# Four scheduling edits in a three-layer transformer kernel: when weight blocks are converted, how rows of a norm are interleaved, and where a rotation stands among scans

### What is the reference?

```
x = x + even_mixer(rmsnorm(x, g_even)) ;  x = x + mlp(rmsnorm(x, g_mlp0))
x = x + odd_mixer(rmsnorm(x, g_odd))   ;  x = x + mlp(rmsnorm(x, g_mlp1))
x = second_block(rmsnorm(x, g_final), p)
mlp(h)        = relu(h @ w1)**2 @ w2
rmsnorm(x, g) = x * rsqrt(mean(x*x) + eps) * g
recurrence:  h[t] = a[t]*h[t-1] + b[t], once forward and once backward, summed
rope(q):     q*cos + rotated(q)*sin
```

### What was edited?

Four edits, none of which changes what is computed:

1. `eout_row` and `oout_row` on ACT: the third block of `up0` (block 21) is prepared ahead of row 0 of the norm, formerly ahead of row 2. In the odd layer the second block of `up1` (110) is prepared ahead of row 0, formerly row 1, and the third (111) ahead of row 3, formerly row 4.
2. `norm` on DVE: `ahead` is 0 for `eout` and `oout_b`, formerly 1, so row m is added, split and summed before row m+1 is taken in.
3. `beside_last` on ACT: the `prepare` of one block ahead of the exponentials in steps 1 to 12 of the last layer is gone. The `prepare` in `between_last`, behind the copies, takes its work over.
4. DVE in the odd layer: `lru_scan(1)` and `lru_sum(0)` stand ahead of evictions that they followed, and `rotate(6, ...)` stands ahead of `lru_scan(3)`.

```diff
             def eout_row(m):
-                prepare(SUB0["eout"] // SUBS + (3 if m < 2 else 4 if m < 6 else 5))
+                prepare(SUB0["eout"] // SUBS + (4 if m < 6 else 5))
                 act.wait_ge(z_ready, TILE0["eout"] + m + 1)
...
             def oout_row(m):
-                prepare(SUB0["oout_b"] // SUBS + (3 if m < 1 else 4 if m < 4 else 5))
+                prepare(SUB0["oout_b"] // SUBS + (4 if m < 3 else 5))
                 act.wait_ge(z_ready, TILE0["oout_b"] + m + 1)
...
             def beside_last(step):
                 if step >= 1:
                     for name in Z_DONE[step - 1]:
                         after_zin(name)
-                if 1 <= step <= DILATED // 2:
-                    prepare(min(block0 + Z_BLOCKS[step - 1] + RING - 1, prepared[0]))
...
             def norm(name, gain, ready=None, taken_from=None, before_spread=None):
 
-                ahead = {"down0": 2, "down1": 2, "eout": 1, "oout_b": 1}.get(taken_from, 0)
+                ahead = 2 if taken_from and taken_from.startswith("down") else 0
...
             scaled("oin_b", 1, z1(OIN[10]))
             lru_scan(0)
+            lru_scan(1)
             scaled("oin_b", 2, z1(OIN[11]))
+            lru_sum(0)
             scaled("mq", 0, mla["qr"][0], 1)
             scaled("mq", 1, mla["qn"][0], 1)
-            lru_scan(1)
-            lru_sum(0)
             lru_scan(2)
+            rotate(6, mla["qr"][0], P, 3, (tmp[:, 2, :], tmp[:, 3, :]))
             lru_scan(3)
             TTn(decay_tmp(1), decay_tmp(1), states(5), ALU.add).then_inc(part_scanned, 1)
             dve.wait_ge(part_scanned, 1)
-            rotate(6, mla["qr"][0], P, 3, (tmp[:, 2, :], tmp[:, 3, :]))
```

### What did one profiled run look like?

The page is one execution under the profiler, slowest core; times in us unless marked ns, Lnnn a source line. Parts: engine busy times, 40 slices in busy tenths (PEclk is TensorE's granted clock), DMA queues, the critical chain, the costliest instruction groups (busy, mean ns, idle before and its releaser), DMA issues.

```text
span 1542.4 us, 20388 instructions
## 1 busy us (share of the span) xinstructions
PE 1460.9 (95%) x7122; PEld 1145.5 (74%) x7122; DVE 785.9 (51%) x1405; ACT 612.9 (40%) x1110; POOL 569.3 (37%) x236
## 2 busy tenths in 40 slices
PE   6988999999999999889999999999989999899996
PEld 5656878888888887446778888888867777566785
DVE  6884542223444678794542223444566346566434
ACT  5443432232222437664432232222343344554432
POOL 3222354444444354111354444444425532122341
PEclk9999999999999999899999999999989999899998
DMA  5211232223233222100222223323213421111221
GB/s 212 76 60 52 86 107 97 95 95 96 95 95 95 82 96 86 51 28 28 69 96 95 95 95 97 99 99 99 97 55 109 130 89 56 41 55 47 78 69 55
DMA packets 36624, 129.55 MB, mean 84 GB/s; under 512 B 4048, under 2 KB 4176, under 8 KB 36560
## 3 DMA queue, kind: packets, MB, share of 16 engines
q1 hardware_dynamic: 35136, 124.80, 24.7%
q10 hardware_dynamic: 1424, 3.90, 0.7%
HBM read 126.58 MB, written 2.10 MB: 83 GB/s over the span
## 4 chain that ended last, share of the span: by engine, by line
PE 45%; issue 37%; POOL 13%; DVE 4%; ACT 1%; POOLq 0%; DVEq 0%; ACTq 0%
POOL w L623 13%; PE bank L640 13%; PE bank L642 13%; PE bank L641 13%; PE bank L765 2%; PE bank L779 2%; PE bank L745 1%; PE bank L1077 0%; PE bank L709 0%; DVE rms L1626 0%; DVE arena L2041 0%; DVE opC L1591 0%; DVE arena L2151 0%; PE bank L698 0%; ACT tmp L1238 0%
## 5 line engine op out<-in xcount | busy, mean ns | idle before, releaser
L623 POOL TENSOR_TENSOR w<-raw,w 128x1024 fp32r<-128x1024 f32 x232 | 569.1, 2456 | 940.0 <-ACT w L1180 561.2
L640 PE MATMUL bank<-opC,w 128*128 128x512 f32 x624 | 254.7, 408 | 15.0 <-DVE opC L1591 10.4
L642 PE MATMUL bank<-opC,w 128*128 128x512 f32 x624 | 246.2, 395 | 0.0
L641 PE MATMUL bank<-opC,w 128*128 128x512 f32 x624 | 245.8, 394 | 0.0
L1753 DVE TENSOR_TENSOR mlp_op<-arena,mlp_op 128x512 fp32r<-128x512 f32 x64 | 144.5, 2260 | 188.7 <-ACT mlp_op L1295 188.7
L1267 ACT ACTIVATE w<-raw 128x1024 fp32r<-128x1024 f32 x126 | 133.2, 1057 | 239.5 <-PE bank L642 239.5
L640 PE MATMUL bank<-mlp_op,w 128*128 128x512 f32 x544 | 212.2, 390 | 3.0 <-ACT arena L1385 1.4
L642 PE MATMUL bank<-mlp_op,w 128*128 128x512 f32 x544 | 211.7, 389 | 0.0
L641 PE MATMUL bank<-mlp_op,w 128*128 128x512 f32 x544 | 211.7, 389 | 0.0
L640 PE MATMUL bank<-opA,w 128*128 128x512 f32 x416 | 162.8, 391 | 2.2 <-DVE arena L1748 1.4
L642 PE MATMUL bank<-opA,w 128*128 128x512 f32 x416 | 161.9, 389 | 0.0
(11 more groups left out here) (215 smaller groups left out, 1929.6 us busy)
## 6 DMA issues: line engine op xcount, KB each, us to landing
raw<-stream_dram SPq DMA_DIRECT2D x232, 512.0 KB, 3.4
out_t_dram<-arena SPq DMA_DIRECT2D x8, 256.0 KB, 2.1
x<-x_t_dram SPq DMA_DIRECT2D x4, 256.0 KB, 5.7
x<-x_t_dram ACTq DMA_DIRECT2D x4, 256.0 KB, 7.2
rope<-ropes_dram ACTq DMA_DIRECT2D x2, 512.0 KB, 6.6
con<-consts_dram ACTq DMA_DIRECT2D x1, 993.5 KB, 7.7
arena<-p_t_dram ACTq DMA_DIRECT2D x1, 512.0 KB, 3.6
par<-params_dram ACTq DMA_DIRECT2D x1, 253.5 KB, 3.8
```

The source lines that it names most:

```text
L623: pool.tensor_tensor(w_lo[:, j, :], raw[:, j, :], w_hi[:, j, :].bitcast(F32), ALU.subtract).then_inc(lo_made, 1)
L640: pe.matmul(out, wh, hi, start=first, stop=False)
L641: pe.matmul(out, wh, lo, start=False, stop=False)
L642: return pe.matmul(out, wl, hi, start=False, stop=last)
```

### What were the times without the change?

| | us |
|---|---|
| three runs | 1544.21, 1546.48, 1551.45 (median 1546.48) |
| the profiled execution | 1544.21 |
| its span in the profile | 1542.4 |
| PE busy | 1460.9 (95% of the span) |
| DVE busy | 785.9 (51%) |
| ACT busy | 612.9 (40%) |
| POOL busy | 569.3 (37%) |

### What happened to the run time?

Change in run time: +1.6%.

The changed kernel took 1571.2 us (median of 4 runs, 1570.35 to 1573.85) against 1546.4 for the kernel before in the same comparison: ratio 1.0162, 95% interval 1.0147 to 1.0176, so 25 us slower (22.7 to 27.2). The forecast was 1563, range 1552 to 1573. The profiled execution took 1571.54 us, its span is 1569.8, which is 27.4 more than before. The direction is as forecast, and so are the four places. The sum was 17.9 us: 7 us of the timed rise and 9.5 us of the rise between the two traces are not in it, and in place C a step of the mechanism was missed.

A forecast was written before the change was run, and what follows sets the result against it. PE, busy 95% of the span, was taken as the bound. A 4.7, B -0.4, C +1.0 and D 12.6 gave 17.9 us on the profiled 1544.2: 1562.1, median put at 1563, range 1552 to 1573.

The forecast's parts named there:

- C: Odd layer's scans and rotation: lru_b starts 4.65 us later, rotation held by POOL; +1.0 us, bounds -2 and +3.
- A: Norm rows behind eout: 2.74 us each against PE's 2.04, some held by POOL; costs 4.7 us, bounds 1.8 and 6.5.
- B: Norm rows behind oout_b: slower rows covered by three blocks of work; -0.4 us, bounds -1.15 and +1.
- D: Last layer, steps 1 to 12: blocks converted late in steps 2 to 6; costs 12.6 us, bounds 9 and 16.
- The 1.7 given back at step 7: Last layer: PE's 2.45 us wait for DVE before step 7's values falls to about 0.75, -1.7 us.
- 1.7 us net: Clock in the last layer: 1.7 each behind waits of 3.2 and 4.3, less 1.7 no longer lost behind step 7's wait.
- The upper bound of 16: Last layer: D at 16 us if all late waits bring a slow clock and step 3 is late by 2.1.
- upper rival: Whole kernel: delays feed on each other, A 6.5, C 3, D 16, total 1570 us; chance 0.15.

The follow-up runs named there:

- x_norm: Edits 1 and 2 alone (blocks converted earlier, norm rows taken one by one) on the kernel before: ratio 1.0041, +6.3 us.
- x_scan_rot: Edit 4 alone (scan, sum and rotation moved) on the kernel before: ratio 1.0052, +8.0 us.
- x_rot: Kernel before with only the rotation moved ahead of lru_scan(3): ratio 1.0002, +0.3 us.
- x_scan: Kernel before with only lru_scan(1) and lru_sum(0) moved ahead of evictions, rotation left behind lru_scan(3): ratio 0.9988, -1.9 us.
- x_prep: Edit 3 alone (the prepare ahead of the last layer's exponentials removed) on the kernel before: ratio 1.009, +13.9 us.
- x_again: The kernel before, unchanged, timed under a new name: ratio 1.0005, +0.8 us.
- x_blocks: Edit 1 alone (blocks converted earlier, norm rows still one ahead) on the kernel before: ratio 0.998, -3.1 us.
- x_prep6: Kernel before with the early conversion left out in step 6 of the last layer only: ratio 0.9996, -0.6 us.
- x_best: Kernel before with edit 1 and the scan half of edit 4 (rotation left behind lru_scan(3)): 1543.9 us, ratio 0.9978.
- x_best_late: As x_best, with the last layer's scaling of row 7 of x moved from tile 13's eviction to tile 17's: 1541.3 us, ratio 0.9958 to the kernel before.
- x_norm_late22: Edits 1 and 2 on the kernel before, but block 22 converted behind row 7, not ahead of row 6: ratio 1.0023, +3.6 us.
- x_ahead: Edit 2 alone (norm rows one by one, conversions where they were) on the kernel before: ratio 1.0037, +5.7 us.

### Why was the prediction right, and where it was not?

**A** was put at 4.7 us and is 3.9 in the changed kernel's trace, 4.5 with edits 1 and 2 alone. The changed kernel's stretch has 1.0 us less slow clock in it than before, x_norm's only 0.2. The steps hold: rows of 2.74 us, row 0 held by POOL's block, row 6 held by the next (0.95 us, not 1.2). Block 22 placed later gives back 0.9, so the hold is shown. The Trainium skill's rule on two SBUF inputs ("SBUF — State Buffer", Who interferes with whom) is borne out by these rows again.

**B** was put at -0.4. The wait fell by 0.67 in the trace. What I gave no thought to is that it would have been 3.2 us if edit 1 had not come with edit 2.

**C** is the step that failed: put at +1.0, between -2 and +3, it measured +8.0 (5.7 to 10.4) alone, 6.6 of them seen in this place in the trace of x_scan_rot. In the changed kernel's trace C and B together rose by 4.3 us. Each time up to the second pair of scores was right: `lru_b` 4.65 us later (4.56 in x_scan_rot), the rotation's last instruction held by POOL, the attention 0.45 us later (0.6), DVE's owed `lru_scan(3)` ahead of the reductions. I wrote that the attention's gain in clock would not be kept because of that owed scan, and stopped there. The scan is late, so PE stands idle for 3.0 us, which takes back the 3.1 us that the first pair gains at full clock. Behind that idle stretch the clock is down to half once more, now on the work that follows. In x_scan_rot it was 0.60 over 638 to 650, 4.8 us lost, where the kernel before ran at full clock. x_rot shows the same with the other half of the edit undone, and x_scan shows that without the owed scan the cost is gone from the total. A further part of the 8.0 us, slow clock behind the later waits of the same attention (in 670 to 700 the clock was 0.89 in x_scan_rot and 0.94 before), is seen but not explained. From the second pair to `mlp1` unchanged code took from 144.6 to 147.3 us (x_norm, x_prep), the three kernels with the owed scan 148.3 to 150.4. So of the 5.9 us behind that pair, up to 2.7 may be the clock's own spread and not the edit.

**D** was put at 12.6 us; it is +13.9 (11.3 to 16.6) alone and 14.9 in the changed kernel's trace. The late times by step were forecast as 1.2, 1.3, 2.6, 3.2, 4.3 and are 0.9, 0.7, 2.5, 3.2, 4.3: 11.5 together and not 12.6. The 1.7 given back at step 7 is 1.68. A wait of 0.69 us for block 19 was put at nothing. The clock was mis-sized for the changed kernel: 1.7 us net were counted, and its window from 1195 to 1245 loses 5 us (0.90 over 50), where before the one slow stretch there lost 1.8 (0.94 over 1195 to 1225), so 3.2 net. In the trace of x_prep the same window loses 3.5 us (0.93 over 50), which is 1.7 net, as forecast. The upper bound of 16 does not follow from its own terms: the late waits with step 3 at 2.1 are 13.4, five slow stretches of 1.7 add 8.5, less 1.7 and 1.7 at step 7, which is 18.5.

**Outside the four places** the trace rose by 4.4 us, of which nothing was forecast: 2.6 us ahead of 120 and 1.8 behind step 11. The first is clock alone. PE's wait of 2.57 us at 85 is the same in both traces, but behind it the clock was 1.00 before and 0.80 over 85 to 102 in the changed kernel, with the same instructions. It is no effect of the edits: x_prep, whose code is unchanged there, has the same 0.80 over 85 to 102.

The range held (1571.2 in 1552 to 1573) by 1.8 us, and this was in part luck. It reached so far up because of its upper rival, whose reason was not the right one: it had the delays of A, C and D at their bounds, and what happened is that A and the late waits of D stayed at or under their values and the clock took more. The forecast itself had 17 us of the 25.

### What carries over to other kernels?

A wait that is moved isn't only moved in time: ask what follows it, whether matmuls that PE is bound by or a wait that it has anyway, and count the slow stretch that may come there. When an instruction is brought forward past another, cost the one that is now owed and what comes behind it, up to the first point where both orders are level. A preparation that looks early is often there because its consumer comes in the same step; compare the time at which it would be ready in its new place with the time of the first use, row by row, before taking it away.

### What did the runs show of the hardware that I had not expected?

Behind a wait of the same length the clock of PE either stayed at 2.4 GHz or fell to 1.2 for some us, with the same instructions of PE before it. The wait of 2.31 us in the odd attention was followed by 16 small matmuls in 1.09 us (full clock) in eight profiles: the kernel before, x_again, x_scan, x_blocks, x_prep6, x_best, x_best_late and x_norm_late22. It took 1.97 to 1.98 us in x_rot, x_norm, x_ahead and the changed kernel, 1.81 in x_prep and 1.29 in x_scan_rot. So a single profile tells the clock cost of a wait only to within a few us over the whole program, and differences of 2 to 4 us between two traces in unchanged code are no effect of an edit.
